# Encoder trunk on eight cores: hand-placed ScalarE table loads, VectorE steps split in two or three, and new step orders on every engine

**Trace summary.** How to read it: one execution, slowest core, us unless ns; L and a number is a source line. 1 busy time by engine, 2 the same in 40 slices (tenths; PEclk the granted TensorE clock), 3 DMA queues, 4 the chain that set the end, 5 groups by cost and what they waited for, 6 DMA issues and landing times.

```text
span 3905.5 us, 61289 instructions; the slowest of 8 cores (3861.0 to 3905.5 us)
## 1 busy us (share of the span) xinstructions
PE 3666.5 (94%) x17826; PEld 1673.6 (43%) x17826; DVE 2516.2 (64%) x3690; ACT 2166.4 (55%) x3247; POOL 344.0 (9%) x594
## 2 busy tenths in 40 slices
PE   5899999977899999999999999889999999999999
PEld 2344444433344444444444444334444444444444
DVE  4688888875566776767766675576555555545433
...
GB/s 177 161 162 162 164 163 165 149 182 234 199 254 212 240 261 240 266 233 268 231 260 236 260 223 203 185 221 212 239 205 246 209 207 223 223 231 201 198 174 115
DMA packets 365587, 819.40 MB, mean 210 GB/s; under 512 B 37760, under 2 KB 145488, under 8 KB 359376
## 3 DMA queue, kind: packets, MB, share of 16 engines
...
HBM read 739.88 MB, written 197.14 MB: 240 GB/s over the span
## 4 chain that ended last, share of the span: by engine, by line
PE 65%; DVE 9%; issue 8%; ACT 8%; DMA 7%; SPq 1%; another core or an unknown queue 1%; POOL 1%; DVEq 0%; ACTq 0%; POOLq 0%
PE pfall L485 41%; PE pfall L639 15%; PE pfall L611 4%; DVE xm L993 2%; PE pfall L565 2%; PE pfall L551 2%; DMA YA<-guth 1%; ACT xm L846 1%; PE pfall L620 1%; SPq L1392 1%; DVE ib L1012 1%; DMA wr<-WB 1%; ACT ra L824 1%; DMA xr<-x 1%
## 5 line engine op out<-in xcount | busy, mean ns | idle before, releaser
L485 PE MATMUL pfall<-hTa,wr 128*128 128x512 bf16 x2816 | 623.6, 380 | 12.3 <-DVE ff L1155 5.4
L639 PE MATMUL pfall<-wr,ff 128*128 128x512 bf16 x2816 | 616.8, 380 | 13.5 <-DVE ff L1155 13.5
L485 PE MATMUL pfall<-hTb,wr 128*128 128x512 bf16 x2816 | 619.5, 380 | 5.1 <-ACT hTb L910 2.9
L639 PEld LDWEIGHTS pfall<-wr,ff 128*128 128x128 bf16 x2816 | 275.4, 98 | 346.6 <-issue 19.7
L485 PEld LDWEIGHTS pfall<-hTa,wr 128*128 128x128 bf16 x2816 | 274.0, 98 | 347.6 <-issue 25.6
L485 PEld LDWEIGHTS pfall<-hTb,wr 128*128 128x128 bf16 x2816 | 275.5, 98 | 339.1 <-issue 8.8
L485 PE MATMUL pfall<-h,wr 128*128 128x512 bf16 x1664 | 375.7, 383 | 10.8 <-ACT gu L884 5.3
L1146 DVE SCALAR_TENSOR_TENSOR sgf<-sgf,pfall 128x512 f32<-128x512 f32 x176 | 120.5, 686 | 301.7 <-ACT sgf L926 301.7
L1021 DVE TENSOR_TENSOR_SCAN ib<-ra,car,ib 128x512 f32<-128x512 f32 x224 | 287.5, 1284 | 23.7 <-DVE ib L1012 0.5
L926 ACT ACTIVATE sgf<-pfall 128x512 f32<-128x512 f32 x176 | 103.8, 595 | 298.3 <-PE pfall L485 287.2
L485 PE MATMUL pfall<-hT,wra 128*128 128x512 bf16 x1024 | 235.1, 384 | 19.2 <-DMA wra<-WB 11.8
...
## 6 DMA issues: line engine op xcount, KB each, us to landing
...
ya<-YA SPq DMA_DIRECT2D x128, 256.0 KB, 6.5
...
```

The lines of the kernel that those rows point to most:

```text
L485: ins = e.matmul(out, lhsT=w(k), rhs=h[:, k, lo:lo + TT], start=(k == 0), stop=(k == KC - 1))
L639: ins = e.matmul(P.psum(first), lhsT=P.ff[f][:, s * 128:(s + 1) * 128], rhs=w[:, f - 4 * ch, :], start=(f == 0), stop=(f == FC - 1))
```

**Old kernel.**

| what | value |
|---|---|
| three timed runs | 3900.25, 4241.12, 4531.19 us |
| profiled execution, its own time | the record keeps none beside its span; the nearest timed run is 3900.25 us |
| profiled execution, span of the slowest core | 3905.5 us |
| spans of all eight cores | 3861.0 to 3905.5 us |
| TensorE matmul busy | 3666.5 us, 94% |
| VectorE busy | 2516.2 us, 64% |
| ScalarE busy | 2166.4 us, 55% |
| mean granted TensorE clock, die 0 and die 1 | 0.982 and 0.980 |
| chain that ended last, TensorE's share | 65% |
| HBM read and written | 739.88 and 197.14 MB, 240 GB/s over the span |

**Computes.**

```python
D_MODEL, SEQ, DEPTH, CHUNK, D_FF = 1024, 4096, 2, 128, 2816
for l in range(DEPTH):
    h = _rmsnorm(x, norm1_g[l])
    z = h @ w_in[l]                                   # columns [u | v | lru_x | lru_gate | gate_A | gate_B]
    # gMLP: u = gelu(zu); v = layernorm(gelu(zv)); 128x128 mixing matrix per group and chunk
    y_a = _gmlp_branch(z[..., :c0], z[..., c0:c1], ...)
    # RG-LRU: 4-tap convolution, then for both directions
    #   r, i = sigmoid(blockdiag(xc)); a = exp(-8 r softplus(-lam)); b = sqrt(1 - a*a) * (i * xc)
    #   h = scan(h*a + b);   result (h_fwd + h_bwd) * gelu(zg)
    y_b = _rglru_branch(z[..., c1:c2], z[..., c2:c3], ...)
    merged = sigmoid(z[..., c3:c4]) * y_a + sigmoid(z[..., c4:]) * y_b
    x = x + merged @ w_out[l]
    h = _rmsnorm(x, norm2_g[l])
    gu = h @ w_ffn_in[l]
    x = x + (silu(gu[..., :D_FF]) * gu[..., D_FF:]) @ w_ffn_out[l]
return _rmsnorm(x, final_g)
```

**Modification.** ScalarE's table loads are written by hand: the program remembers which table is loaded, and loads another ahead of a step that needs it; tanh steps keep whichever of their two tables is there. On VectorE, steps that held a chain of dependent instructions become steps of their own: the three-tap convolution `cv` becomes `cv`, `cw`, `cx`; the gate product and scan `i2` become `i2` and `sc`; `a2` becomes `a2` and `a3`, `y` becomes `y` and `y2`. The arithmetic is the same instructions on the same operands. The slots of some DMA rings go down by one. All step lists are written anew; the P stage of most engines is folded into A0, and the M7 list of several queues takes in what was in A6 and A7.

```diff
-SLOTS = {"lxa": 6, "sh": 2, "sxc": 3, "shf": 2, "sya": 4, "sgp": 3, "lxm": 2, "lhf": 3, "lya": 3, "lx": 4, "sxl": 4, "lw": 11,
-         "lht": 1, "so": 4, "lg": 2, "lv": 1, "lb": 1, "ls": 1, "sln": 2, "ct": 8, "wr0": 8, "wg": 2}
+SLOTS = {"lxa": 6, "sh": 2, "sxc": 3, "shf": 2, "sya": 3, "sgp": 3, "lxm": 2, "lhf": 3, "lya": 3, "lx": 4, "sxl": 3, "lw": 11,
+         "lht": 1, "so": 3, "lg": 1, "lv": 1, "lb": 1, "ls": 1, "sln": 1, "ct": 8, "wr0": 8, "wg": 2}
...
+SET_OF = {"ex": "exp_and_others", "kx": "exp_and_others", "sr": "sqrt_and_others", "gv": "gelu_apprx_tanh_and_others",
+          "gu": "gelu_apprx_tanh_and_others", "gg": "gelu_apprx_tanh_and_others"}
+HAS_TANH = ("exp_and_others", "gelu_apprx_tanh_and_others")
...
     for st in P.plan.order["act"]:
         kind, key = st[0], st[1:]
+
+        wants = SET_OF.get(kind)
+        if kind == "la":
+            wants = ("exp_and_others", "exp_and_others", "sqrt_and_others")[key[0]]
+        elif kind in ("gt", "tg", "tb", "sg") and table not in HAS_TANH:
+            wants = "exp_and_others" if kind == "gt" else "gelu_apprx_tanh_and_others"
+        if wants and wants != table:
+            table = wants
+            e.preload_act_table_set(table)
...
         elif kind == "i2":
+            l, d, j, c = key
+            ib = P.ibof(l, d, j)
+            q.wait_ge(*at("i1", l, d, j, c))
+            q.wait_ge(*at("sr", l, d, j, c // 4))
+            e.tensor_mul(out=ib[:, c, :], in0=ib[:, c, :], in1=P.xm(l, d, j, c)).then_inc(sem(st), 1)
+
+        elif kind == "sc":
             l, d, j, c = key
             ib, ra = P.ibof(l, d, j), P.ra
...
-            q.wait_ge(*at(*st, part=1))
+            q.wait_ge(*at("i2", l, d, j, c))
             e.tensor_tensor_scan(out=flow(ib), data0=flow(ra), data1=flow(ib), initial=start,
                                  op0=mult, op1=add).then_inc(sem(st), 1)
...
     "M7": {
         "pe": """
-op:0,0,0,0 op:0,0,0,1 op:0,0,1,0 op:0,0,1,1 op:0,0,2,0 t2:0,0,0 op:0,0,2,1 op:0,0,3,0 op:0,0,3,1 t2:0,0,1
+r:0,1,0,7 op:0,0,0,0 op:0,0,0,1 op:0,0,1,0 op:0,0,1,1 op:0,0,2,0 op:0,0,2,1 op:0,0,3,0 t2:0,0,0 op:0,0,3,1 t2:0,0,1
...
         "dve": """
-a1:0,0,7 a2:0,0,6 a2:0,0,7 i2:0,1,0,4 i2:0,1,0,5 m1:0,0,7 m2:0,0,2 y:0,0,6 y:0,0,7 m4:0,0,2 m2:0,0,3 m2:0,0,4
-m4:0,0,3 m4:0,0,4 i2:0,1,0,6 i2:0,1,0,7 m2:0,0,5 m4:0,0,5 m2:0,0,6 m2:0,0,7 m4:0,0,6 m4:0,0,7 oa:0,0,0,0
...
+y2:0,0,1 sc:0,0,0,4 sc:0,0,0,5 m1:0,0,3 a1:0,0,2 a2:0,0,2 sc:0,0,0,6 a1:0,0,3 a3:0,0,2 sc:0,0,0,7 i1:0,1,0,0
+a2:0,0,3 i1:0,1,0,1 i1:0,1,0,2 y:0,0,2 y2:0,0,2 a3:0,0,3 i1:0,1,0,3 y:0,0,3 y2:0,0,3 m1:0,0,4 a1:0,0,4 a2:0,0,4
...
```

More of the change, by code:

```diff
@@ L688, in scalar_program @@
     at, sem = P.at, P.sem
+    table = "exp_and_others"
+    e.preload_act_table_set(table)
     def guth_free(l, j, c, t):
@@ L986, in vector_program @@
                 q.wait_ge(*(at("zc", 1, j + 1, c) if j < NT - 1 else at("zl")))
+            n = 8 * j + c - 2 if l == 0 else c - 2
+            if n >= 0:
+                q.wait_ge(*at("cx", l, n // 8 if l == 0 else j, n % 8))
             e.tensor_copy(out=zb[:, lo:lo + 3], in_=P.halo(l, j)[:, c, :]).then_inc(sem(st), 1)
             q.wait_ge(*at("zc", l, j, c, part=2))
[L989 to L995, removed]
+            q.wait_ge(*at(*st, part=1))
+            e.scalar_tensor_tensor(out=x, in0=zb[:, k:k + TT], scalar=cols[:, k * 8 + c:k * 8 + c + 1], in1=x,
+                                   op0=mult, op1=add).then_inc(sem(st), 1)
+        elif kind in ("cw", "cx"):
+            l, j, c = key
+            zb, x, cols = P.zbuf(l, j, c), P.xm(l, l, j, c), P.cols[l]
+            k = (1 if l == 0 else 2) + (kind == "cx")
+            q.wait_ge(*at("cv" if kind == "cw" else "cw", *key))
+            e.scalar_tensor_tensor(out=x, in0=zb[:, k:k + TT], scalar=cols[:, k * 8 + c:k * 8 + c + 1], in1=x,
+                                   op0=mult, op1=add).then_inc(sem(st), 1)
         elif kind == "i1":
@@ L1058, in vector_program @@
                 op0=mult, op1=add).then_inc(sem(st), 1)
-            q.wait_ge(*at(*st, part=1))
+        elif kind == "a3":
+            gu, th = (P.guth(*key, t) for t in range(2))
+            q.wait_ge(*at("a1", *key))
+            q.wait_ge(*at("a2", *key))
             e.tensor_mul(out=gu, in0=gu, in1=th).then_inc(sem(st), 1)
@@ L1101, in vector_program @@
             gu, th = (P.guth(l, j, c, t) for t in range(2))
-            q.wait_ge(*at("a2", *key))
+            q.wait_ge(*at("a3", *key))
             q.wait_ge(*at("m1", *key))
-            q.wait_ge(*at("i2", 0, 0, j, c))
+            q.wait_ge(*at("sc", 0, 0, j, c))
             e.tensor_mul(out=th, in0=P.ib[:, c, :], in1=P.pair(l, j, c, 0)).then_inc(sem(st), 1)
-            q.wait_ge(*at(*st, part=1))
+        elif kind == "y2":
+            gu, th = (P.guth(*key, t) for t in range(2))
+            q.wait_ge(*at("y", *key))
             e.tensor_add(out=gu, in0=gu, in1=th).then_inc(sem(st), 1)
@@ new lines @@
+u:0,0,5 ga:0,0,5 z:0,1,3 gm:0,0,4 gm:0,0,5 g:0,0,6 g:0,0,7 z:0,1,4 gb:0,0,6 gb:0,0,7 u:0,0,6 z:0,1,5 ga:0,0,6
+u:0,0,7 ga:0,0,7 z:0,1,6 gm:0,0,6 gm:0,0,7 z:0,1,7""",
+        "act": """
+cA:0,0 nA:0,1 cA:0,1 nA:0,2 nA:0,3 nA:1,0 cA:0,2 kx:0 cA:0,3 cE:0 zc:0,0,0 xb:0,0,0,0 nA:1,1 gt:0,0,0,0 zc:0,0,1
+ex:0,0,0,0 zc:0,0,2 xb:0,0,0,1 zc:0,0,3 zc:0,0,4 cA:1,0 cA:1,1 zc:0,0,5 gv:0,0,0,0 gt:0,0,0,1 xb:0,0,0,2 gt:0,0,0,2
+xb:0,0,0,3 gv:0,0,0,1 gv:0,0,1,0 ex:0,0,0,1 nA:1,2 zc:0,0,6 zc:0,0,7 nA:1,3 ex:0,0,0,2 xb:0,0,0,4 gt:0,0,0,3
@@ L1659 @@
+lxa:2,3 lw:0,g,1,0 sya:0,0,5 sxc:0,1,0 lw:0,gB,1,0""",
     },
@@ new lines @@
+gu:0,0,5 zc:0,1,3 zc:0,1,4 gg:0,0,6 tb:0,0,6 xb:0,0,1,1 gu:0,0,6 gg:0,0,7 tb:0,0,7 tg:0,0,6 tg:0,0,7 xb:0,0,1,2
+gu:0,0,7 xb:0,0,1,3 zc:0,1,5 zc:0,1,6 car:0,0,0""",
+        "dve": """
+cv:0,0,6 a1:0,-1,7 a2:0,-1,7 i1:0,0,0,0 hA:1,2 bn:0,0,0,0 bn:0,0,0,1 m1:0,-1,7 ag:0,0,0 cw:0,0,6 bn:0,0,1,0
+cv:0,0,7 cw:0,0,7 cx:0,0,6 cx:0,0,7 a3:0,-1,7 vn:0,0,0 hA:1,3 y:0,-1,6 y:0,-1,7 bn:0,0,1,1 bn:0,0,2,0 ag:0,0,1
+vn:0,0,1 i1:0,0,0,1 bn:0,0,2,1 ag:0,0,2 y2:0,-1,6 i1:0,0,0,2 i1:0,0,0,3 bn:0,0,3,0 vn:0,0,2 bn:0,0,3,1 y2:0,-1,7
@@ L1718 @@
+a3:0,0,7 ag:0,1,2 bn:0,1,3,0 bn:0,1,3,1 i1:0,0,1,5 y:0,0,7 ag:0,1,3 i2:0,0,1,0 i2:0,0,1,1 vn:0,1,2 i2:0,0,1,2
+m1:0,1,0 i2:0,0,1,3 i1:0,0,1,6 m1:0,1,1 y2:0,0,7 vn:0,1,3 a1:0,1,0 sc:0,0,1,0 sc:0,0,1,1 a2:0,1,0 i1:0,0,1,7
+a3:0,1,0 a1:0,1,1 y:0,1,0 a2:0,1,1 y2:0,1,0 a3:0,1,1 sc:0,0,1,2 sc:0,0,1,3 y:0,1,1 i2:0,0,1,4 i2:0,0,1,5 i2:0,0,1,6
+i2:0,0,1,7""",
         "pool": """
-ez ct:A,0,0 pA:1,2 pA:1,3 wg:0,1,0 wg:0,1,1 pv:0,0,0 pv:0,0,1 pv:0,0,2 pv:0,0,3 ct:A,0,1 ct:A,0,2 ct:A,0,3
-ct:A,0,4 ct:A,0,5""",
+pA:1,2 ez""",
@@ L1759 @@
[L1759 to L1760 removed]
+lw:0,g,-1,1""",
     },
@@ new lines @@
+ct:M,-1,7 p1:-1,1""",
+        "sp": """
+sya:0,-2,6 sya:0,-2,7 sgp:0,-1,0 lw:0,gB,-1,1 sgp:0,-1,1 lw:0,g,-1,2 sya:0,-1,0 lw:0,gB,-1,2 sgp:0,-1,2 sxc:0,-1,1
+sya:0,-1,1 sgp:0,-1,3 lw:0,g,-1,3 lw:0,gB,-1,3 sya:0,-1,2 sgp:0,-1,4 sgp:0,-1,5 sya:0,-1,3 sxc:0,0,0 lw:0,g,0,0
+sya:0,-1,4 sgp:0,-1,6 lw:0,gB,0,0 sgp:0,-1,7 sxc:0,0,1 sya:0,-1,5 sya:0,-1,6 lw:0,g,0,1 lw:0,gB,0,1 sgp:0,0,0
+lxm:0,1,0,0 sya:0,-1,7 lhf:0,0,0 sgp:0,0,1 lw:0,g,0,2 sya:0,0,0 lw:0,gB,0,2 lxm:0,1,0,1 sya:0,0,1 sgp:0,0,2
+lya:0,0,0 sgp:0,0,3 lw:0,g,0,3 lhf:0,0,1 sya:0,0,2 lya:0,0,1 lw:0,gB,0,3 lw:0,wo,0,0 lw:0,wo,0,1 lhf:0,0,2
@@ L1811 @@
+lw:1,v,0,3 lw:1,u,0,0 lw:1,ga,0,0 sxc:1,0,0 lw:1,u,0,1 lw:1,ga,0,1 lw:1,u,0,2 lw:1,ga,0,2 sya:1,0,0 sya:1,0,1
+lw:1,u,0,3 lw:1,ga,0,3 lw:0,fi,-1,0 sya:1,0,2 sya:1,0,3""",
     },
@@ new lines @@
+fo:0,0,0,2,3 fo:0,0,0,3,0 fo:0,0,0,3,1 fo:0,0,0,3,2 fo:0,0,0,3,3 fo:0,0,0,4,0 fo:0,0,0,4,1 fo:0,0,0,4,2
+fo:0,0,0,4,3 fo:0,0,0,5,0 fo:0,0,0,5,1 fo:0,0,0,5,2 fo:0,0,0,5,3 fo:0,0,1,0,0 fo:0,0,1,1,0 fo:0,0,1,2,0
+fo:0,0,1,3,0 fo:0,0,1,4,0 fo:0,0,1,5,0 fo:0,0,1,0,1 fo:0,0,1,1,1 fo:0,0,1,2,1 fo:0,0,1,3,1 fo:0,0,1,4,1
+fo:0,0,1,5,1 fo:0,0,1,0,2 fo:0,0,1,1,2 fo:0,0,1,2,2 t1:0,0 fo:0,0,1,3,2 fo:0,0,1,4,2 fo:0,0,1,5,2 fo:0,0,1,0,3
+fo:0,0,1,1,3 fo:0,0,1,2,3 fo:0,0,1,3,3 fo:0,0,1,4,3 t1:0,1 fo:0,0,1,5,3""",
+        "act": """
@@ new lines @@
+sg:0,0,19 sg:0,0,20 gt:0,1,-1,7 ex:0,1,-1,5 ex:0,1,-1,6 sg:0,0,21 ex:0,1,-1,7 sq:0,1,-1,1 sr:0,1,-1,1 n1:0,0
+car:0,1,-1 n1:0,1 n1:0,2 c1:0,0 c1:0,1 n1:0,3""",
+        "dve": """
+fr:0,1,1,2 m2:0,0,7 m4:0,0,6 fr:0,1,1,3 m4:0,0,7 h1:1,2 oa:0,0,0,0 h1:1,3 oa:0,0,0,1 cv:1,1,0 cw:1,1,0 oa:0,0,1,0
+cx:1,1,0 cv:1,1,1 oa:0,0,1,1 cv:1,1,2 cw:1,1,1 h2:0,0,0 cx:1,1,1 cw:1,1,2 cx:1,1,2 cv:1,1,3 cw:1,1,3 cv:1,1,4
+cx:1,1,3 cw:1,1,4 cv:1,1,5 cx:1,1,4 oa:0,0,2,0 cw:1,1,5 h2:0,0,1 cx:1,1,5 oa:0,0,2,1 oa:0,0,3,0 oa:0,0,3,1
@@ new lines @@
+m4:0,-1,7 fr:0,0,1,3""",
+        "pool": """
+p1:0,2""",
+        "sp": """
+lw:0,fi,0,1 sya:1,1,4 lw:0,fi,0,2 lw:0,fi,0,3 lw:0,fi,0,4 lw:0,fi,0,5 lw:0,fi,0,6 sxc:1,1,1 lw:0,fi,0,7 lw:0,fi,0,8
+lxm:0,1,-1,0 lw:0,fi,0,9 lw:0,fi,0,10 sya:1,1,5 sya:1,1,6 shf:1,1,0 lw:0,fi,0,11 sya:1,1,7 lw:0,fi,0,12
+lw:0,fi,0,13 lxm:0,1,-1,1 lhf:0,-1,0 lhf:0,-1,1 lw:0,fi,0,14 lw:0,fi,0,15 lw:0,fi,0,16 lw:0,fi,0,17 lw:0,fi,0,18
```

(87 more changed lines are left out.)

895 lines of the change are left out of this document (398 added, 497 removed), and 6 rows, old and new, of the table TILE.

**Effect.** Change in run time: -0.41%.

The changed kernel takes 0.9959 of the time of the kernel before (95% interval 0.9943 to 0.9975): 0.4% less, some 16 us of 3900 (3900.25 x 0.0041).

A forecast was written before the change was run, and what follows sets the result against it. The prediction took TensorE to bound the kernel, with only 239 us idle to win. Start 8, first turn 15, second turn 12, settled stages 10 and table loads 2 sum to 47 us: 3900 - 47 = 3853 us, range 3795 to 3905.

The forecast's parts named there:

- the second turn: Turn to F, 2300 to 2800 us: of TensorE's 40 us idle there, 12 us were expected back.
- the first turn: Turn from A to M, 700 to 900 us: 15 of TensorE's 45 idle us expected back, single steps filling each other's waits.
- the sum: Whole kernel: gains of 8 + 15 + 12 + 10 + 2 = 47 us, so 3900 - 47 = 3853 us.
- the settled stages: All settled stages, with their small waits (8 us of 200 idle in an A stage): 10 us of gain together.
- the start: First 100 us, 46 us idle, waiting for first loads with DMA engines full: 5 to 10 us of gain.
- TensorE bounds the kernel, and only its idle time can be won.: Whole kernel: TensorE busy 3666.5 of 3905.5 us; only 239 idle us, and a little clock behind the gaps, can be won.
- The table loads: ScalarE, 1.283 us each: about as many table changes as before, hardly any reaching TensorE, 0 to 3 us of gain.
- The plan fits its planner's durations and not the chip's: Strongest way to slower: full engine lists wait for one late step; 2 us more in each of 24 stages makes 3950 us.

**Why the prediction was wrong in size.**

The forecast was 47 us, from 3900 to 3853, within 2%. The kernel did become faster and stayed within 2%, but the gain is 16 us, a third of the forecast. **The main cause of the measured gain is the new order of the steps at the second turn (stages MX, F0 and F1):** with the new lists there alone, and the old ones (the order of the kernel before) everywhere else, the kernel took 0.9965 of the time before (0.9945 to 0.9986), the full change 0.9959 (0.9943 to 0.9975). With the new lists at the first turn alone it took 0.9994 (0.9980 to 1.0009).

**The step that failed is the sum: it took the settled stages as 10 us more to win, beside what the turns win, and the start as 8.** In the mean core, one profiled execution each, the settled stages lost 13.5 us (A1 to A6 +8.7, M6 +4.5, M5 to M0 -3.2, F2 to the end +3.5) and the start won nothing (+1.3). The new order closed the gap at the first turn in part at the cost of the stages on both sides of it.

- **"TensorE bounds the kernel, and only its idle time can be won."** Right. TensorE was busy for 3666.5 us before and 3664.3 after. Placed loads, split steps and shorter DMA rings with the old order took 1.0008 of the time before (0.9986 to 1.0031), although ScalarE was busy for 31 us more. VectorE's 44 us less, which came with the new order, are no work saved: its 3690 instructions overlap more.
- **The start, 5 to 10 us.** Missed. From the beginning to the end of the first tile's stage it went from 185.7 to 187.0 us, a difference inside the noise. In the mean of the cores TensorE waited 11.1 us for the first small weights (before 18.1), but 13.2 us for the first normalised rows (before 4.9): the time only changed its name. The DMA engines were full in both (share 1.08 and 1.09).
- **The first turn, 15 us.** The stretch itself (stages A7 and M7) won more than forecast, 23.9 us, but with its neighbours only 10.7. Of the waits named there, the one for the merged tile stayed (21.6 to 23.8 us in the mean of the cores); the one for the feed-forward product went from 8.3 to 0.9, and it begins at 1031 us on the core of the rows, outside the stretch of 700 to 900 us whose 45 idle us were priced. With the new order in A7 and M7 alone, they took 15.8 us less than with the old lists and M6 13.8 more. Of these 13.8 us some 8 were a wait for one gate weight, whose load GpSimd's list then issued at 1050 us and no longer at 893. With that load early the wait was gone, yet the ratio was 0.9995: M6 was still 7.7 us longer, with 5 us more of short waits for weights, VectorE and ScalarE. Only with the new M lists behind it does some of the gain stay: 9.4 us by the end of M6 in the full change, 18 us with the old lists up to A6 and the new ones behind, against the old order in the same code. It shows in the mean of the cores more than in the slowest.
- **The second turn, 12 us.** The right place, but over-sized: 474.0 to 467.1 us, and 10.0 us with the new order there alone, against the old order in the same code. All five kernels with the new order there took 466.3 to 467.1 us, all five with the old one 474.0 to 478.9. TensorE's waits in it went from 38.9 to 31.0 us in the mean of the cores, above all those for ScalarE's results (28.3 to 20.1).
- **The settled stages, 10 us.** Missed: 13.5 us were lost. M5 to M0 differ by less than the noise. With the old lists each of the stages F2 to F5 takes 160.6 us on nearly every core, which leaves nothing to win, while some cores now wait up to 4.4 us for a normalised tile.
- **The table loads, 0 to 3 us.** Nothing measurable of them reaches TensorE; wrong that their number stays: 227 became 256. 20 of the 29 came with placing them by hand, with the order unchanged (247 loads), and only 9 with the new order. The Trainium skill, page "ScalarE: Activation LUTs", section "What ACT_TABLE_LOAD costs", gives 1283 ns for the load and about 1380 ns more for a drain. The trace agrees with the first, 1283 ns in every group, and doesn't show the second: on core 1 a load begins at 855.17 us, 0.01 us after the end of the instruction ahead, and the next instruction begins at 856.47.
- **What the sum didn't have at all: the metric is the slowest of eight cores.** The mean core gained 20 us (3878.6 to 3858.3), the slowest 14 (3898.4 to 3884.3), since the standard deviation of the cores rose from 13.8 to 17.7 us. The full change and the two experiments that keep its settled lists behind the first turn have 16.2 to 17.7 us; the six with the old ones there have 12.3 to 13.9, the kernel before 13.8. So the wider spread comes with the new settled lists; which of their waits makes it was not isolated. The time of a single M stage doesn't tell: from M5 to M1 it is 196.8 to 207.4 us after and 199.0 to 203.9 before, but 197.9 to 206.8 in the experiments with the old settled lists.
- **"The plan fits its planner's durations and not the chip's", with shorter rings.** The rings cost nothing measurable, as said. One late step was found, the gate weight, with a wait of 2.6 to 11.6 us a core; with its load put early the full kernel stood at 0.9955 (0.9933 to 0.9977), not clearly better. That the planner's durations are to blame wasn't shown.
